# Attention scores of an even and an odd head issued side by side, both decay parts in one product, and gathered rows added at an even pace

### What does this kernel compute?

```python
def fox_attention(q, k, v, log_f):
    T = q.shape[1]
    c = jnp.cumsum(log_f, axis=1).transpose(0, 2, 1)
    scale = FOX_HEAD_DIM ** -0.5
    outs = []
    for blk in range(T // QUERY_BLOCK):
        q0 = blk * QUERY_BLOCK
        q1 = q0 + QUERY_BLOCK
        s = jnp.einsum('bqhd,bkhd->bhqk', q[:, q0:q1], k[:, :q1]).astype(jnp.float32) * scale
        s = s + c[:, :, q0:q1, None] - c[:, :, None, :q1]
        mask = jnp.arange(q1)[None, :] <= jnp.arange(q0, q1)[:, None]
        pr = jax.nn.softmax(jnp.where(mask, s, MASK_VALUE), axis=-1)
        outs.append(jnp.einsum('bhqk,bkhd->bqhd', pr.astype(v.dtype), v[:, :q1]))
    return jnp.concatenate(outs, axis=1)
...
def peer_ffn(h, wq, keys, u, v):
...
        act = jax.nn.gelu(jnp.einsum('thkd,td->thk', u[idx], xb).astype(jnp.float32), approximate=False)
        return jnp.einsum('thk,thkd->td', (gate * act).astype(xb.dtype), v[idx])
```

### What does the change do?

Score tiles are numbered so that the two of a round belong to an even and an odd head and to the same block of queries (head_tile). Both are now scored at the start of the round: the even head's product, on partitions 0 to 63, alternates with the odd head's, on partitions 64 to 127, in pieces of at most 256 columns, each head in its own bank. The low and high parts of the decay lie in one tile, at partitions 0 and 32 of each half, with zeros between them, and one product over 40 partitions adds both. The rest of the round is put in another order on TensorE, ScalarE and VectorE. For the gathered rows, ADDED is now a straight line over tiles 6 to 127, and GpSimd sends a gather about five tiles ahead of its use instead of three at the start and four ahead. The parts of the diff left out replace s // NT and s % NT by head_tile in three more helpers and raise a semaphore count by two.

```diff
--- before.py
+++ after.py
@@ -37,9 +37,7 @@
 for chunk_ in range(NK - FIRST_CHUNK):
     DOTS.append(min(DOTS[-1] + 1 + (chunk_ >= 58 and chunk_ % 2 == 0), SLOTS - LATE_DOTS))
 FIRST_GATHER = 11
-ADDED = [0] * (LATE_DOTS + 1)
-for tile_ in range(LATE_DOTS + 1, NK):
-    ADDED.append(ADDED[-1] + 1 + (tile_ % 4 == 0 and ADDED[-1] < tile_ - 3))
+ADDED = [max(0, (tile_ - LATE_DOTS) * SLOTS // (NK - 1 - LATE_DOTS)) for tile_ in range(NK)]
 UBUF, VBUF = 5, 8
 URING, VRING = 3, 4
 ABANKS, GBANKS, IOTA_BANK = (4, 5, 0), (1, 2), 3
@@ -48,6 +46,7 @@
 TILE_SLOTS = 4
 LEVELS = 8
 MASKED = 6
+LOW_ROW = 32
 
 STAIR = [TOPK // (a + 1) for a in range(TOPK)]
 CAND = sum(STAIR)
@@ -141,9 +140,9 @@
         arena = sb("arena", [P, 25600])
         work = sb("work", [P, 2048])
 
-        negc_hi = sb("negc_hi", [FH, T], F32R)
-        negc_lo = sb("negc_lo", [FH, T], F32R)
-        head_row = sb("head_row", [FH, FH], F32R)
+        negc_parts = sb("negc_parts", [FD + LOW_ROW + FH, T], F32R)
+        negc_hi, negc_lo = ([negc_parts[r:r + FH, :] for r in (at, FD + at)] for at in (0, LOW_ROW))
+        head_row = sb("head_row", [FD + LOW_ROW + FH, FH], F32R)
         ff_bias = sb("ff_bias", [FH, 1])
         stat = sb("stat", [P, NT, 12])
         mv = sb("mv", [P, NT, 2])
@@ -453,6 +452,10 @@
         def bank(g):
             return ps[:, g % BANKS, :]
 
+        def head_tile(s):
+
+            return 2 * (s // (2 * NT)) + s % 2, s // 2 % NT
+
         def fox_s_bank(s):
 
             return ps[:, (0, 5)[s % 2], :]
@@ -621,35 +624,41 @@
                     project(o4, k in (2, 3, 6))
 
 
-                def fox_scores(s):
-
-                    hd, i = s // NT, s % NT
+                def fox_scores(j):
+
+                    i = j % NT
                     n = (i + 1) * P
-                    o = fox_s_bank(s)
-                    if s >= 2:
-                        pe.wait_ge(probs_ready.sem, layer * probs_ready.per_layer + s - 1)
-                    rows_ = slice(FD * (hd % 2), FD * (hd % 2) + FD)
-                    nc.tensor.matmul(o[:, 0:n], fqT[rows_, hd // 2, i * P:(i + 1) * P], fkT[rows_, hd // 2, 0:n],
-                                     start=True, stop=False)
-
-                    for part_ in (negc_lo, negc_hi):
-                        nc.tensor.matmul(o[:, 0:n], head_row[:, hd:hd + 1].to_broadcast([FH, P]), part_[:, 0:n],
-                                         start=False, stop=False)
-                    pr.mark(nc.tensor.matmul(o[:, n - P:n], ident_b, cmask_b, start=False, stop=True), scored)
+                    if j >= 1:
+                        pe.wait_ge(probs_ready.sem, layer * probs_ready.per_layer + 2 * j)
+                    pieces = [(0, n)] if n <= 2 * P else [(0, 2 * P), (2 * P, n)]
+                    for k, (c0_, c1_) in enumerate(pieces):
+                        for s in (2 * j, 2 * j + 1):
+                            hd = head_tile(s)[0]
+                            rows_ = slice(FD * (hd % 2), FD * (hd % 2) + FD)
+                            nc.tensor.matmul(fox_s_bank(s)[:, c0_:c1_], fqT[rows_, hd // 2, i * P:(i + 1) * P],
+                                             fkT[rows_, hd // 2, c0_:c1_], start=(k == 0), stop=False)
+                    for s in (2 * j, 2 * j + 1):
+                        o, hd = fox_s_bank(s), head_tile(s)[0]
+                        rows_ = slice(FD * (hd % 2), FD * (hd % 2) + LOW_ROW + FH)
+                        nc.tensor.matmul(o[:, 0:n], head_row[rows_, hd:hd + 1].to_broadcast([LOW_ROW + FH, P]),
+                                         negc_parts[rows_, 0:n], start=False, stop=False)
+                    for s in (2 * j, 2 * j + 1):
+                        o = fox_s_bank(s)
+                        pr.mark(nc.tensor.matmul(o[:, n - P:n], ident_b, cmask_b, start=False, stop=True), scored)
 
                 def fox_turn(s):
 
                     pe.wait_ge(probs_ready.sem, layer * probs_ready.per_layer + s + 1)
                     if s >= 1:
                         pe.wait_ge(probsT_ready.sem, layer * probsT_ready.per_layer + s)
-                    for j in range(s % NT + 1):
+                    for j in range(head_tile(s)[1] + 1):
                         mm = nc.tensor.transpose(fox_t_bank[:, j * P:(j + 1) * P], probs[:, s % 2, j * P:(j + 1) * P],
                                                  ident)
                     pr.mark(mm, probs_turned)
 
                 def fox_values(s):
 
-                    hd, i = s // NT, s % NT
+                    hd, i = head_tile(s)
                     pe.wait_ge(probsT_ready.sem, layer * probsT_ready.per_layer + s + 1)
                     if s >= 1:
                         pe.wait_ge(fox_out.sem, layer * fox_out.per_layer + s)
@@ -718,28 +727,25 @@
                 pe.wait_ge(qk_ready.sem, layer * qk_ready.per_layer + 12)
                 pe.wait_ge(silu_ready.sem, layer * silu_ready.per_layer + NT)
                 for j in range(NH + 1):
+                    carried = j >= 1 and (j - 1) % NT < NT - 1
                     if j < NH:
-                        fox_scores(2 * j)
+                        fox_scores(j)
+                    if j >= 1:
+                        fox_turn(2 * j - 2)
+                    if j < NH:
                         if j == 0:
                             pe.wait_ge(v_ready.sem, layer * v_ready.per_layer + 8)
                         level_products(j)
-                    carried = j >= 1 and (j - 1) % NT < NT - 1
                     if j >= 1:
+                        fox_values(2 * j - 2)
                         fox_turn(2 * j - 1)
                     if carried:
                         decay_turn(j - 1)
                     if j >= 1:
-                        fox_values(2 * j - 2)
-                    if j < NH:
-                        fox_scores(2 * j + 1)
-                    if j >= 1:
                         hg_outputs(j - 1)
-                    if j < NH:
-                        fox_turn(2 * j)
+                        fox_values(2 * j - 1)
                     if carried:
                         state_update(j - 1)
-                    if j >= 1:
-                        fox_values(2 * j - 1)
 
 
                 PLE_FREED = [at_ready, at_ready, probs_ready, probs_ready, state_ready, probsT_ready, o_out, fox_out]
@@ -926,7 +932,7 @@
 
                 def fox_copy(s):
 
-                    n = (s % NT + 1) * P
+                    n = (head_tile(s)[1] + 1) * P
                     act.wait_ge(probs_turned.sem, layer * probs_turned.per_layer + s + 1)
                     if s >= 2:
                         act.wait_ge(pv_done.sem, layer * pv_done.per_layer + s - 1)
...
@@ -960,20 +966,19 @@
                                                  accum_out=ssq[:, i * HH + hd:i * HH + hd + 1]), squares)
 
                 for j in range(NH + 1):
+                    if j >= 1:
+                        fox_copy(2 * j - 2)
                     if j < NH:
                         fox_exps(2 * j)
                     if j >= 1:
+                        fox_scaled(2 * j - 2)
                         fox_copy(2 * j - 1)
-                        if (j - 1) % NT < NT - 1:
-                            decay_copy(j - 1)
-                        fox_scaled(2 * j - 2)
                     if j < NH:
                         fox_exps(2 * j + 1)
                     if j >= 1:
+                        if (j - 1) % NT < NT - 1:
+                            decay_copy(j - 1)
                         hg_copy(j - 1)
-                    if j < NH:
-                        fox_copy(2 * j)
-                    if j >= 1:
                         fox_scaled(2 * j - 1)
                     if j % NT == 1 and j // NT + 1 < HH:
                         level_exps(j // NT + 1)
@@ -1250,13 +1255,11 @@
                 gather_u(SLOTS - 1)
                 v_lo_part(3)
                 pool.wait_ge(a_full.sem, layer * a_full.per_layer + NK)
-                for s in range(3):
-                    gather_v(s)
-                sent = 3
+                sent = 0
                 for j in range(1, NK):
                     if j + URING < NK:
                         v_lo_part(j + URING)
-                    while sent < min(j + 4, SLOTS, VBUF + (ADDED[j - 2] if j > 1 else 0)):
+                    while sent < min(ADDED[min(j + 5, NK - 1)] + 1, SLOTS, VBUF + (ADDED[j - 2] if j > 1 else 0)):
                         gather_v(sent)
                         sent += 1
                 for s in range(sent, SLOTS):
@@ -1319,6 +1322,9 @@
                 last = nc.vector.tensor_tensor(lb_all[:, k, :], lb_all[:, k, :], lb_t[:, 0, :], ALU.subtract)
             first(last)
 
+            first(nc.vector.memset(negc_parts[:].bitcast(F32), 0.0))
+            first(nc.vector.memset(head_row[:].bitcast(F32), 0.0))
+
             dve.wait_ge(x_in.sem, 16)
             dve.wait_ge(emb_in.sem, 32)
             def root0(ins):
@@ -1330,7 +1336,9 @@
             assert before[0] == dve_step.before, before[0]
```

(16 more changed lines are left out.)

### Where does the old version spend its time?

How to read it: one execution, slowest core, us unless ns; L and a number is a source line. 1 busy time by engine, 2 the same in 40 slices (tenths; PEclk the granted TensorE clock), 3 DMA queues, 4 the chain that set the end, 5 groups by cost and what they waited for, 6 DMA issues and landing times. The chain is left out here.

```text
span 3497.6 us, 47039 instructions
## 1 busy us (share of the span) xinstructions
PE 3312.7 (95%) x17370; PEld 2930.5 (84%) x17370; DVE 2561.4 (73%) x4637; ACT 1385.3 (40%) x2698; POOL 2068.5 (59%) x1388
## 2 busy tenths in 40 slices
PE   5999799899999999999989997998999999999996
PEld 4777589899999978888777766898999998788885
DVE  5945339996876588888867643599868655888888
ACT  1234013366666533333212440133666664333332
POOL 5920576666677655555479025776666776655552
PEclk9999899999999999999989998999999999999998
DMA  3310223588889999999723002255888999999994
GB/s 119 96 55 13 73 85 127 170 296 301 302 326 349 343 363 375 355 355 355 251 72 97 31 25 85 74 171 191 290 299 294 346 350 361 357 364 355 355 353 167
DMA packets 312676, 817.12 MB, mean 234 GB/s; under 512 B 22272, under 2 KB 119552, under 8 KB 309120
## 3 DMA queue, kind: packets, MB, share of 16 engines
q1 hardware_dynamic: 112256, 349.02, 28.9%
q0 software_dynamic: 73728, 268.47, 19.9%
q10 hardware_dynamic: 126464, 196.63, 16.2%
HBM read 712.84 MB, written 101.19 MB: 233 GB/s over the span
## 5 line engine op out<-in xcount | busy, mean ns | idle before, releaser
L1229 POOL TENSOR_TENSOR u_lo<-panel,u_hi 128x1024 fp32r<-128x1024 f32 x256 | 634.2, 2478 | 334.8 <-ACT u_hi L1031 330.9
L582 PE MATMUL ps<-hT_hi,u_lo 128*128 128x384 f32 x2048 | 703.6, 344 | 9.1 <-POOL u_lo L1229 9.1
L582 PE MATMUL ps<-hT_lo,u_hi 128*128 128x384 f32 x2048 | 687.6, 336 | 0.0
L582 PE MATMUL ps<-hT_hi,u_hi 128*128 128x384 f32 x2048 | 687.3, 336 | 0.0
L582 PE MATMUL ps<-v_hi,w_lo 128*128 128x512 f32 x1536 | 600.1, 391 | 13.0 <-DVE w_lo L1746 12.8
L582 PE MATMUL ps<-v_lo,w_hi 128*128 128x512 f32 x1536 | 599.2, 390 | 0.0
L582 PE MATMUL ps<-v_hi,w_hi 128*128 128x512 f32 x1536 | 599.0, 390 | 0.0
L1181 POOL TENSOR_TENSOR ring_hi<-panel,cst 128x512 fp32r<-128x512 f32 x244 | 272.8, 1118 | 503.7 <-PE ps L565 302.3
L1246 POOL TENSOR_TENSOR v_lo<-panel,v_hi 128x1024 fp32r<-128x1024 f32 x128 | 313.9, 2452 | 398.7 <-ACT v_hi L1093 398.6
L1093 ACT CAST v_hi<-panel 128x1024 fp32r<-128x1024 f32 x256 | 269.0, 1052 | 634.0 <-PE ps L582 611.5
L1031 ACT CAST u_hi<-panel 128x1024 fp32r<-128x1024 f32 x256 | 268.1, 1048 | 445.5 <-PE ps L582 441.0
(11 more groups left out here) (258 smaller groups left out, 5816.2 us busy)
## 6 DMA issues: line engine op xcount, KB each, us to landing
panel<-in_u SPq DMA_DIRECT2D x256, 512.0 KB
panel<-in_v SPq DMA_DIRECT2D x256, 512.0 KB
gate_scratch<-arena ACTq DMA_DIRECT2D x24, 2048.0 KB
act_scratch<-arena ACTq DMA_DIRECT2D x124, 384.0 KB
arena<-act_scratch ACTq DMA_DIRECT2D x62, 768.0 KB
arena<-gate_scratch ACTq DMA_DIRECT2D x62, 768.0 KB
panel<-in_w_in SPq DMA_DIRECT2D x28, 1024.0 KB, 5.2
panel<-in_wq SPq DMA_DIRECT2D x16, 1024.0 KB, 5.0
```

The lines of the kernel that those rows point to most:

```text
L582: mm = nc.tensor.matmul(o, lhs[a], rhs[b_], start=(start and n == 0), stop=(stop and n == 2))
L1229: pr.mark(nc.gpsimd.tensor_tensor(u_lo[:, j % URING].rearrange("p c n -> p (c n)"), u_tile(j), u_hi[:, j % URING].rearrange("p c n -> p (c ...
```

### How fast was the old version?

| | |
|---|---|
| time before, median of 3 runs | 3496.46 us (3492.28 to 3502.75) |
| profiled execution, its own time | 3499.44 us |
| its span in the profile | 3497.6 us |
| TensorE (PE) busy | 3312.7 us, 95% |
| VectorE (DVE) busy | 2561.4 us, 73% |
| GpSimd (POOL) busy | 2068.5 us |
| ScalarE (ACT) busy | 1385.3 us, 40% |
| mean granted TensorE clock | 0.977 |

### What happened to the run time?

The edit saved 1.4% of the run time.

The changed kernel takes 3448.37 us, median of 4 runs (3447.93 to 3450.44), beside 3498.45 us for the kernel before: ratio 0.9859, 95% interval 0.9842 to 0.9876. The forecast had the direction and called for 27 us; 48 us came against the 3496.46 us that it started from, 50 us against the kernel before measured again beside the changed one.

A forecast was written before the change was run, and what follows sets the result against it. The prediction took TensorE to bound the kernel in the attention stage and the second product. From 3496 us it took off 22 us for attention and 5 us for the second product, giving about 3469 us, range 3450 to 3490.

The forecast's parts named there:

- 5 us for the second product: Second product: later gathers and evenly paced row adding shrink early crowding of transfers; 5 of 12.8 us of w_lo waits saved.
- 22 us for attention: Both attention stages: net gain of 11 us a layer, from 17 us less TensorE work and 6 us given back.
- TensorE bounds the attention stage: Second layer's attention stage: TensorE busy for 127.49 of 130 us, against 77.50 for VectorE and 64.06 for ScalarE.
- One decay product instead of two removes 8 us a layer: Attention, 32 tiles a layer: about 16 us of decay products, of which dropping one of two removes about 8 us.
- Neighbours in different halves overlap; 9 of at most 16 us a layer: Attention: alternating even and odd heads overlap in the array, saving up to 16 us a layer; 9 us counted, for added weight loads.
- 6 us a layer given back for coupled banks: Attention: both score banks must be free and ScalarE's second exponential delays the decay copy; about 0.4 us in each of 16 rounds.
- The way to slower: Attention: no head overlap, only 8 us a layer saved, 32 rounds each wait 1.2 us; about 3518 us; slower by over 0.3%: 0.06.

### Why the direction was right and the size too small

The kernel became 48 to 50 us faster, where 27 us were forecast. The main causes, by what putting each back cost: the later and thinner sending of the gathered v rows at the start of the second product is worth 16.6 us (19.1 us with the even pace of adding), and the attention change the other 30, by heads in different halves of the partitions (14.5 us when taken away alone), one decay product instead of two (7.8 us alone), 34.1 us when both are taken away. These last two overlap in effect: with both heads in one half the merge is worth 19.6 us, with two decay products the halves are worth 26.3 us. Two terms of the forecast were too small: 5 us for the second product, where 18 to 19 came, and 22 us for attention, where 29 to 36 came.

Point by point:

- **TensorE bounds the attention stage.** Right. It was busy for 98% of it; its products from start to start fell by 26 us a layer (scores 23.5 to 9.0, decay 15.9 to 6.1, mask 4.0 to 2.2), and the stages fell from 124.9 and 123.2 to 106.3 and 106.1 us.
- **One decay product instead of two removes 8 us a layer.** Right in size without overlap: with both heads of a round in one half of the partitions, two products instead of one cost 19.6 us for both layers, 9.8 a layer, of which TensorE's products are 7.5. With the heads in different halves it was worth 7.8 us in all and 4.9 us a layer of TensorE's products, as the two heads' decay products then overlap.
- **Neighbours in different halves overlap; 9 of at most 16 us a layer.** Right in mechanism, too small. With one head's products issued after the other's, scores and merged decay took 29.2 us a layer; alternating they took 15.1 us, 14.1 us less. The reason given for holding back, that two pieces bring weight loads of their own, did not bite: even within one half, and with two decay products as before, the scores of a pair of 512 columns took 1.92 us in pieces against 2.10 us in one piece each, so the added weight loads cost nothing that shows. With overlap and one decay product the pair took 1.30 us, scores and decay, without overlap 2.38.
- **6 us a layer given back for coupled banks.** Right kind, a little small. Products fell by 26 us a layer and the stage by 18, so 8 us went to waits and to the new order, and TensorE's listed waits for ScalarE's copies rose from 2.3 to 14.0 us in all. That slack is also why the overlap, 11.6 us of TensorE's work a layer, was worth only 7.0 us of the stage. Alternation and the new order by themselves gave nothing that shows in the time: without different halves and without the merge the kernel took 3482.46 us, 3 to 5 us above an estimate for the old attention beside the new gathers, a kernel that was not run. Net the forecast had 22 us for attention; the stages show 36, less 2.7 us at the start, and with the old gathers and pace put back 29 us of the gain were left.
- **5 us from the second product.** This step failed most: the second products became 18.3 us shorter in the traces, and putting the old sends and pace back cost 19.1 us. The forecast took 5 of the 12.8 us for which TensorE is listed as waiting for w_lo, an operand that VectorE makes from the loaded gates, as if no more could be lost. All 12.8 us went, and more. In the first 80 us of the first layer's second product the kernel before ran 317 matmuls and the changed one 356; 39 at 0.225 us are the 8.8 us that this layer lost. Its listed wait was 5.3 us. The rest lies in stretches where TensorE looks fully busy. TensorE stood idle for 3.7 us there, from 1244 to 1248 us of the span, and from 1247 us on the granted clock was at the lower of its two levels, 1.2 GHz, for 6.8 us, then at 2.4 GHz again. Five us of each, in the kernel before:

```profile
1249.00:1254.00 5.00, 5.00 (x13) 3.92 (x12) 4.13 (x5) 2.17 (x4) 2.92 (x1) 0.50 1.01 325
1255.00:1260.00 5.00, 5.00 (x24) 4.13 (x23) 4.96 (x7) 2.12 (x3) 1.01 (x1) 1.00 0.66 220
```

  At half the clock 13 matmuls ran instead of 24, so the 6.8 us cost about 3.4 us, an estimate; with the wait that is 8.7 us. In the second layer it was 7.5 us of waits and 3.4 us at the lower clock. In the changed kernel the clock stayed at 2.4 GHz in both second products. The chain of waits of the kernel before, here in its second layer, shows what TensorE waited for in the end:

```profile
2939.17 31.65 DMA arena<-gate_scratch
...
3003.48 36.74 DMA arena<-gate_scratch
```

  Two loads of gates took 32 and 37 us to land. The first of them was issued 2.6 us into the product; the load at this place took 21.0 us in the changed kernel, and 32.2 us with only the old sends put back. After, the chain of the same stretch is TensorE alone:

```profile
2896.92 113.16 PE ps L585 x498
```

- **The way to slower**, no overlap of the heads and 1.2 us of waiting a round, did not come: the heads overlapped, and the wait for ScalarE's copies, the one in the rounds that grew, rose by 12 us over all 32 rounds, 0.4 us a round.

The Trainium skill, "TensorE: Matmul & The Clock Gate", section "Part 3: Packing small matmuls — row/col tiling", states that matmuls at different row positions of the array run at the same time, and gives 3.07 times for four tiles of 32 rows. The runs agree: two heads of 64 rows, scores and decay, took 1.30 us in different halves and 2.38 us in one, 1.8 times for two. The section also says that a weight load overlaps a running matmul only when its row group differs, and in another place that one for the background weight buffer is pulled ahead too. Within one half, pieces in alternation with twice as many weight loads took 1.92 us for the scores of a pair where whole products took 2.10 us, so these loads were hidden here too.

### What carries over to other kernels?

Products over 64 partitions or fewer are to be ordered so that neighbours lie in different halves; here they also wrote to different banks, and one bank was not tried. That saved 45% of the TensorE time of a pair of 512 columns, and nothing when each head's products stayed together with a mask over 128 partitions between the heads. Before pricing such a saving, count how much slack the round has, since the stage gained only 7 of 11.6 us. What a late load costs a matmul stream is read from the count of matmuls in a stretch against an undisturbed one, not from the listed waits, which were 12.8 of 18.3 us here, and transfers that aren't needed yet are to be held back while bulk loads that start a stage are in flight.

### What did the runs show of the hardware?

A small product behind one over 64 partitions paid more than its own time when it was over 8 partitions. The weight load of the decay product after a 512-column score product, in the kernel before and with the heads one after the other over 40 partitions:

```profile
2020.86 0.18 PEld L636 LDWEIGHTS ps<-negc_lo,head_row 8*128 8x128 f32 x1 [0.76 <-issue]
```

```profile
2028.75 0.19 PEld L639 LDWEIGHTS ps<-negc_parts,head_row 40*128 40x128 f32 x1 [0.24 <-issue]
```

The loader stood idle 0.76 us in the one and 0.24 us in the other, and a head of 512 columns fell by 0.42 us where one product of 0.32 us was dropped. With 8 partitions put back in the alternating kernel the scores of a pair took 1.07 us to the next start instead of 0.78. That the height of the product decides whether its weights load early fits all of these, but was not tried by itself.

Products in different halves need not stand next to each other to overlap. With two decay products for each head the kernel issues the even head's low and high product and then the odd head's. With both heads in one half they start in this order, here 256 wide:

```profile
2003.79 0.38 PE L646 MATMUL ps<-negc_low,head_row 8*128 8x256 f32 x1
2004.02 0.28 PE L646 MATMUL ps<-negc_parts,head_row 8*128 8x256 f32 x1
2004.13 0.28 PE L646 MATMUL ps<-negc_low,head_row 8*128 8x256 f32 x1
2004.25 0.28 PE L646 MATMUL ps<-negc_parts,head_row 8*128 8x256 f32 x1
```

With the heads in different halves, 512 wide, both low products start first, and both high ones 0.33 us later:

```profile
2013.35 0.49 PE L645 MATMUL ps<-negc_low,head_row 8*128 8x512 f32 x2
2013.68 0.40 PE L645 MATMUL ps<-negc_parts,head_row 8*128 8x512 f32 x2
```
